# Modulation blocks of a hybrid GLA/HGRN2 layer: 16 of 28 moved from TensorE to VectorE, and the mixer's order and banks changed

### Which function is being tuned?

```python
m = (silu(c) @ w_ada[l] + b_ada[l]).reshape(bsz, 9, d)
mc = (silu(c_ctx) @ w_ada[l] + b_ada[l]).reshape(1, 9, d)
# trunk_layer:
x = residual_post_norm(x, swiglu(modulate(x, m, 0), ffn1_w_in, ffn1_w_out), m[:, 2], 0.5, ...)
xc = residual_post_norm(xc, swiglu(modulate(xc, mc, 0), ffn1_w_in, ffn1_w_out), mc[:, 2], 0.5, ...)
y, _ = token_mixer(modulate(x, m, 1), modulate(xc, mc, 1), ...)
x = residual_post_norm(x, y, m[:, 5], 1.0, ...)
x = residual_post_norm(x, swiglu(modulate(x, m, 2), ffn2_w_in, ffn2_w_out), m[:, 8], 0.5, ...)
# one direction of one head, and the head's output:
o = q_dec @ state + att @ v
o = o * rsqrt(mean(square(o)) + eps) * gain * silu(gate)
```

### What does the change do?

Blocks 20 to 35 of the order, which only the latent stream reads, are no longer multiplied by TensorE: VectorE multiplies each of the eight 128x256 slices by its column of `c_cols` and sums them in `ada_row`. TensorE then turns the row with a product with ones, which also sums over the partitions. The load of the next block waits for VectorE's sum instead of TensorE's product. VectorE's bias step for these blocks moves from the start of a job's work to behind it. In the mixer, the second group's query projection goes to bank 3; the query projection of the third group begins ahead of the last readout of the first group, and it and the next are cut in two with the mean squares between; ScalarE takes both logarithms ahead of the exponentials, and earlier.

```diff
+def for_latent_alone(m):
+    return m >= 20
...
+        def dense_bank(g, name):
+            return 3 if (g, name) == (1, "q") else 2
...
             def ada(m):                                     # GpSimd
-                if m > ADA_FIRST:
+                if m > ADA_FIRST and for_latent_alone(m - 1):
+                    pool.wait_ge(s_ada_row, m - ADA_FIRST)
+                elif m > ADA_FIRST:
                     pool.wait_ge(s_ada_done, m - ADA_FIRST)
...
                     nc.scalar.activation(squares_of(hd), ps[:, ms_bank(g, hd), :], ACT.Ln, bias=eps_rms[:, :],
                                          scale=1.0 / P).then_inc(s_lnms, 1)
+                for hd, _, _ in heads_of(g):
                     act.wait_ge(s_lnms, hd + 1)
...
-                nc.scalar.activation(Q[g % 2], ps[:, 2, :], ACT.Copy, scale=64.0 ** -0.5).then_inc(s_q, 1)
+                nc.scalar.activation(Q[g % 2], ps[:, dense_bank(g, "q"), :], ACT.Copy, scale=64.0 ** -0.5).then_inc(s_q, 1)
...
-                if g and not gla_before:
+                if g:
                     inverse_rms(g - 1)
...
-                if gla_before:
-                    inverse_rms(g - 1)
...
+            def ada_sums(m):                                # VectorE
+                dve.wait_ge(s_ada_loaded, 16 * (m - ADA_FIRST + 1))
+                dve.wait_ge(s_silu_c, 1)
+                ins = nc.vector.tensor_scalar(ada_row[:, :], ada_block[:, 0, :], c_cols[:, 0, 0:1], None, ALU.mult)
+                for k in range(1, KT):
+                    link(ins)
+                    ins = nc.vector.scalar_tensor_tensor(out=ada_row[:, :], in0=ada_block[:, k, :], scalar=c_cols[:, k, 0:1],
+                                                         in1=ada_row[:, :], op0=ALU.mult, op1=ALU.add)
+                ins.then_inc(s_ada_row, 1)
+
             def ada_take(m):
+                if for_latent_alone(m):
+                    ada_sums(m)
+                    return
                 dve.wait_ge(s_ada_done, m + 1 - ADA_FIRST)
                 nc.vector.tensor_copy(ada_row[:, :], ada_row_ps).then_inc(s_ada_row, 1)
...
                         i, idx = JOB[tag, "in", part, j], HID[tag, part, j]
-                        if ada_of(i) is not None:
+                        if ada_of(i) is not None and not for_latent_alone(ada_of(i)):
                             ada_out(ada_of(i))
...
                         between(tag, b)
+                        if ada_of(i) is not None and for_latent_alone(ada_of(i)):
+                            ada_out(ada_of(i))
                         if ada_of(i + 1) is not None:
                             ada_take(ada_of(i + 1))
...
             def ada(m):                                     # TensorE
+                if for_latent_alone(m):
+                    return
...
             def ada_turn(m):
                 pe.wait_ge(s_ada_row, m + 1 - ADA_FIRST)
+                if for_latent_alone(m):
+                    pe.wait_ge(s_ones, 16)
+                    pe.wait_ge(s_ada_out, m - ADA_FIRST)
                 for j in range(2):
-                    ins = nc.tensor.matmul(ada_ps[:, j, :], ada_row[:, j * P:(j + 1) * P], quad_sum[:, :],
-                                           start=True, stop=True)
+                    ins = nc.tensor.matmul(ada_ps[:, j, :], ada_row[:, j * P:(j + 1) * P],
+                                           ones[:, 0:2] if for_latent_alone(m) else quad_sum[:, :], start=True, stop=True)
...
                     if name == "q":
-                        if g:
+                        if g == 1:
+                            pe.wait_ge(s_vev, TT + 4)
+                        elif g:
                             pe.wait_ge(s_gv, heads_of(g)[0][0])
...
                     elif name == "gate0":
                         pe.wait_ge(s_q, g + 1)
+                        if g == 1:
+                            pe.wait_ge(s_gv, 2)
...
-                ins = project(i, P, 0, P, [(2, 0, SEQ, 0)], k0, k1)
+                ins = project(i, P, 0, P, [(dense_bank(g, name), 0, SEQ, 0)], k0, k1)
...
-                dense(nxt, "q")
                 if gla_before:
+                    k0, k1 = (4, 6) if gla else (0, 5)
+                    dense(nxt, "q", k0, k1)
                     mean_squares(g - 1)
+                    dense(nxt, "q", k1, KT)
+                else:
+                    dense(nxt, "q")
                 turn_tails(g, 0)
...
                     readout(g, 1, first)
+                    dense(nxt + 1, "q", 0, 4)
                     readout(g, 1, second)
                     continue
```

More of the change, by code:

```diff
@@ L414, in build @@
         s_ada_out = sem("ada_evacuated")
-        s_ada_row = sem("ada_rows_taken")
+        s_ada_row = sem("ada_rows_or_sums_taken")
         s_ada_turned = sem("ada_rows_turned")
@@ L1126, in ada_out @@
                 dve.wait_ge(s_ada_turned, m + 1 - ADA_FIRST)
-                b = ADA_SEQ[m]
-                bias = cols[:, 2 * b:2 * b + 2].unsqueeze(2).to_broadcast([P, 2, 2])
-                nc.vector.tensor_tensor(mods[:, 2 * b:2 * b + 2, :], ada_ps, bias, ALU.add).then_inc(s_ada_out, 1)
+                b, n = ADA_SEQ[m], 1 if for_latent_alone(m) else 2
+                bias = cols[:, 2 * b:2 * b + 2].unsqueeze(2).to_broadcast([P, 2, n])
+                nc.vector.tensor_tensor(mods[:, 2 * b:2 * b + 2, 0:n], ada_ps[:, :, 0:n], bias, ALU.add
+                                        ).then_inc(s_ada_out, 1)
             def statistics(what, stream, s, i):
@@ L1224, in scale_of @@
                 dve.wait_ge(s_mod, (0, PRE["ctx", 0, TC - 1] + 1, PRE["ctx", 1, TC - 1] + 1)[s])
-                nc.vector.tensor_scalar(scale1[:, :, :], mods[:, 24 * s:24 * s + 8, :], 1.0, None,
+                n = 1 if s == 2 else 2
+                nc.vector.tensor_scalar(scale1[:, :, 0:n], mods[:, 24 * s:24 * s + 8, 0:n], 1.0, None,
                                         ALU.add).then_inc(s_scale, 1)
```

### What did one profiled run look like?

The page is one execution under the profiler, slowest core; times in us unless marked ns, Lnnn a source line. Parts: engine busy times, 40 slices in busy tenths (PEclk is TensorE's granted clock), DMA queues, the critical chain, the costliest instruction groups (busy, mean ns, idle before and its releaser), DMA issues.

```text
span 1466.5 us, 18275 instructions
## 1 busy us (share of the span) xinstructions
PE 1407.5 (96%) x7661; PEld 1157.7 (79%) x7661; DVE 689.6 (47%) x883; ACT 518.7 (35%) x716; POOL 82.3 (6%) x86
## 2 busy tenths in 40 slices
PE   6999999999999999998999999999979999999997
PEld 3777777777789999777877677887769888888885
DVE  6444234333335785453144655667583333433346
ACT  3424211222213546535243434546374231223220
POOL 4000000000000000000010110111000000000000
PEclk9999999999999999999999899999989999999999
DMA  9855545555535665451122111120533422343221
GB/s 298 259 167 155 165 165 173 172 173 165 166 96 135 173 173 154 151 194 48 33 72 54 33 30 44 44 58 18 169 87 91 111 79 80 99 127 91 82 76 58
DMA packets 199105, 172.86 MB, mean 118 GB/s; under 512 B 6362, under 2 KB 166632, under 8 KB 199024
## 3 DMA queue, kind: packets, MB, share of 16 engines
q1 hardware_dynamic: 188968, 133.82, 31.5%
q0 software_dynamic: 9856, 37.78, 7.7%
q10 hardware_dynamic: 200, 0.09, 0.0%
HBM read 169.58 MB, written 2.10 MB: 117 GB/s over the span
## 4 chain that ended last, share of the span: by engine, by line
PE 82%; DVE 7%; ACT 5%; issue 4%; DMA 1%; POOL 0%; ACTq 0%; SPq 0%; DVEq 0%; POOLq 0%
PE ps L1660 24%; PE ps L1661 23%; PE ps L1662 23%; ACT w_hi L711 2%; PE ps L1684 2%; DVE w_lo L1119 1%; PE ps L2081 1%; PE ps L2079 1%; DVE xl L1173 1%; ACT hfull L740 1%; PE ps L2064 1%; DVE xl L1180 1%; PE ps L2028 1%; PE ps L1691 1%; PE ps L1700 1%
## 5 line engine op out<-in xcount | busy, mean ns | idle before, releaser
L1660 PE MATMUL ps<-h_hi,w_lo 128*128 128x512 f32 (+1 forms) x1120 | 396.2, 354 | 9.4 <-DVE h_lo L1166 5.6
L1661 PE MATMUL ps<-h_lo,w_hi 128*128 128x512 f32 (+1 forms) x1120 | 390.1, 348 | 0.0
L1662 PE MATMUL ps<-h_hi,w_hi 128*128 128x512 f32 (+1 forms) x1120 | 389.6, 348 | 0.0
L711 ACT ACTIVATE w_hi<-w_raw 128x2048 fp32r<-128x2048 f32 (+2 forms) x110 | 203.5, 1851 | 379.8 <-PE ps L1662 358.4
L1119 DVE TENSOR_TENSOR w_lo<-w_raw,w_hi 128x2048 fp32r<-128x2048 f32 (+2 forms) x110 | 243.5, 2216 | 197.6 <-ACT w_hi L711 197.4
L1660 PEld LDWEIGHTS ps<-h_hi,w_lo 128*128 128x128 f32 x1120 | 213.0, 190 | 46.4 <-issue 11.3
L1662 PEld LDWEIGHTS ps<-h_hi,w_hi 128*128 128x128 f32 x1120 | 212.8, 190 | 27.8
L1661 PEld LDWEIGHTS ps<-h_lo,w_hi 128*128 128x128 f32 x1120 | 213.2, 190 | 25.5
L1660 PE MATMUL ps<-h_hi,half_lo 128*128 128x512 f32 (+1 forms) x272 | 102.9, 378 | 3.7 <-DVE gate L1521 3.3
L1661 PE MATMUL ps<-h_lo,half_hi 128*128 128x512 f32 (+1 forms) x272 | 98.7, 363 | 0.0
L1662 PE MATMUL ps<-h_hi,half_hi 128*128 128x512 f32 (+1 forms) x272 | 98.5, 362 | 0.0
(11 more groups left out here) (246 smaller groups left out, 1887.6 us busy)
## 6 DMA issues: line engine op xcount, KB each, us to landing
w_raw<-ffn_w_in SPq DMA_DIRECT2D x132, 512.0 KB, 5.2
ada_block<-w_ada POOLq DMA_DIRECT2D x34, 1024.0 KB, 5.9
w_raw<-ffn_w_out SPq DMA_DIRECT2D x60, 512.0 KB, 4.0
half_raw<-w_mix_in SPq DMA_DIRECT2D x48, 256.0 KB, 3.2
w_raw<-w_mix_in SPq DMA_DIRECT2D x8, 512.0 KB, 4.2
w_raw<-ffn_w_out SPq DMA_DIRECT2D x12, 256.0 KB, 4.1
w_raw<-w_mix_out SPq DMA_DIRECT2D x6, 512.0 KB, 5.1
xl<-x SPq DMA_DIRECT2D x4, 512.0 KB, 5.7
```

The costliest lines, as they stand in the source:

```text
L711: nc.scalar.activation(hi, raw, ACT.Copy).then_inc(s_hi[s], 1)
L1660: nc.tensor.matmul(dst, s_low, m_high, start=start, stop=False)
L1661: nc.tensor.matmul(dst, s_high, m_low, start=False, stop=False)
L1662: return nc.tensor.matmul(dst, s_high, m_high, start=False, stop=stop)
```

### What were the times without the change?

| what | value |
|---|---|
| time, median of 3 | 1468.16 us (1467.76 to 1472.41) |
| the profiled execution's own time | 1468.25 us |
| its span in the trace | 1466.5 us |
| TensorE busy (matmul) | 1407.5 us, 96% |
| VectorE busy | 689.6 us, 47% |
| ScalarE busy | 518.7 us, 35% |
| mean granted TensorE clock | 0.986 of full speed |
| chain that ended last | TensorE 82%, VectorE 7%, ScalarE 5%, issue 4% |

### What was predicted before the run?

The prediction took TensorE, busy every microsecond where the blocks are made, as the bound there. Blocks 17.1 us plus mixer 4.5 us gave 21.6 us saved, so 1446.5 us, range 1439 to 1456.

### What happened to the run time?

Run time went down by 1.3%.

| what | before | after |
|---|---|---|
| time, median of 4 | 1467.96 us | 1449.88 us (1448.12 to 1451.53) |
| ratio to before, 95% interval | | 0.9873 (0.9852 to 0.9894) |
| span in the trace | 1466.5 us | 1448.2 us |
| TensorE busy | 1407.5 us | 1390.3 us |
| VectorE busy | 689.6 us | 739.7 us |

The change saves 18.1 us; 21.6 us were forecast. In a second comparison of the same two kernels it saved 21.2 us, with a ratio of 0.9861 (0.9840 to 0.9881).

A forecast was written before the change was run, and what follows sets the result against it.

The forecast's parts named there:

- What leaves a fully busy TensorE leaves the time: First SwiGLU, where modulation blocks are made: TensorE is busy every microsecond at full granted clock, so work removed there saves time.
- The price of one block, 1.07 us by its own busy time: First SwiGLU: one block's products hold TensorE for 1.07 us, while the turn of its row into columns stays.
- The loop of load and sum fits, and nothing TensorE needs is closer than a job away: Moved blocks: sum, issue, landing and sum again take some 10.5 us against 11.6 us left per job, fitting narrowly.
- the way to end slower: Moved blocks: load and sum bind at 14.5 us a block instead of 12.65, about 1493 us; chance of slower 0.04.
- The price of a sum: VectorE, moved blocks: eight chained operations on 128x256 at an estimated 0.45 us each, so 3.6 us a block.
- The mixer, 4.5 us, counted from 6.9 us of waits that would go: Mixer: the other bank removes 3.3 us of waits and earlier mean squares 3.6 us; 4 to 5 us counted.
- ScalarE's new order may push other work back: Mixer: ScalarE's new order may delay other work, so only 4 to 5 us of the 6.9 us were counted.
- The block term: First SwiGLU: sixteen blocks leaving TensorE, at 1.07 us each, save 17.1 us.

### Why was the prediction right in time and direction, with its terms off both ways?

**Main cause.** The kernel got faster because TensorE, which was busy without a gap where the blocks are made (275.4 of 275.4 us from 154.6 to 430.0 us), no longer multiplies sixteen modulation blocks there. With that part alone the time fell by 14.8 us, from 1468.81 to 1454.0 us. The mixer's part alone gave 7.8 us. Together the change gave 18.1 us in one comparison and 21.2 us in another; 21.6 us were forecast.

**What leaves a fully busy TensorE leaves the time: right.** The stretch from the first gate rows to the mixer fell from 590.4 us to 574.8 and 576.5 us in two traces. How much of a stretch is the clock's doing can be estimated from its windows of 4 us: each one's length times what its granted clock lacks of 1.00, summed (the mixer's stretch runs from its first low-rank product to the end, and its clock is summed up to the last large product; low clock while TensorE is idle is counted in, so it is an upper estimate). In us, one trace each:

| kernel | blocks' stretch | low clock | rest | mixer's stretch | low clock | rest |
|---|---|---|---|---|---|---|
| before | 590.4 | 3.4 | 587.0 | 721.5 | 13.6 | 707.9 |
| whole change | 574.8 | 3.4 | 571.4 | 717.0 | 13.7 | 703.3 |
| whole change, second trace | 576.5 | 5.1 | 571.4 | 714.0 | 10.2 | 703.8 |
| blocks' part alone | 577.2 | 5.1 | 572.1 | 721.7 | 13.7 | 708.0 |
| mixer's part alone | 588.5 | 1.7 | 586.8 | 714.0 | 10.2 | 703.8 |
| one term of eight summed | 570.4 | 3.4 | 567.0 | 713.9 | 10.3 | 703.6 |
| takeover three blocks later | 574.4 | 1.7 | 572.7 | 714.0 | 10.2 | 703.8 |
| second group's bank undone | 576.6 | 5.1 | 571.5 | 720.3 | 13.6 | 706.7 |

With the clock taken out, kernels that share a part agree within 0.7 us in its stretch.

**The price of one block, 1.07 us by its own busy time: too small.** In the hidden jobs the distance between two block loads fell from 12.65 to 11.39 us, 1.26 us a block. The timeline of TensorE before the change shows most of the rest. It lies in the matmuls around the products:

```profile
383.80 0.39 PE L1661 MATMUL ps<-h_lo,w_hi 128*128 128x512 f32 x1
384.02 0.39 PE L1662 MATMUL ps<-h_hi,w_hi 128*128 128x512 f32 x1
384.34 1.07 PE L1684 MATMUL ps<-ada_block,c_cols 128*32 128x256 f32 x16
385.34 0.50 PE L1660 MATMUL ps<-h_hi,w_lo 128*128 128x512 f32 x1
385.68 0.40 PE L1661 MATMUL ps<-h_lo,w_hi 128*128 128x512 f32 x1
```

Two ordinary starts in a row are 0.22 to 0.23 us apart. The products start 0.32 us after the matmul before them, and of the two ordinary matmuls behind them the second starts 0.34 us after the first. From 384.02 to 385.68 us it is 1.66 us, where two ordinary steps would be 0.46 us: 1.20 us for the block. The last 0.06 us stays unexplained. Sixteen blocks are worth 16 x 1.26 = 20.2 us, not 17.1. With seven of the eight terms left out, so that nothing waited, the stretch without its low clock was 20.0 us shorter (587.0 to 567.0 us).

**The loop of load and sum fits, and nothing TensorE needs is closer than a job away: wrong at the takeover.** In the hidden jobs it held, with 11.39 us between two loads, where the way to end slower was priced at 14.5 us, and with VectorE waiting 3.1 us per job for other work. At the first moved block it failed. VectorE's timeline there:

```profile
223.65 0.69 DVE L1224 SCALAR_TENSOR_TENSOR xl<-xl,ps 128x512 f32<-128x512 f32 x1
224.25 2.29 DVE L1129 TENSOR_TENSOR w_lo<-w_raw,w_hi 128x2048 fp32r<-128x2048 f32 x1
226.46 0.35 DVE L1134 TENSOR_SCALAR ada_row<-ada_block,c_cols 128x256 f32<-128x256 f32 x1
226.84 3.61 DVE L1137 SCALAR_TENSOR_TENSOR ada_row<-ada_block,c_cols,ada_row 128x256 f32<-128x256 f32 x7
```

TensorE's row for the turn of this block, in the same kernel:

```profile
230.50 0.61 PE L1725 MATMUL ps<-ones,ada_row 128*128 128x2 f32 x4 [3.37 <-DVE ada_row L1137]
```

The job of this block is an output job of 36 matmuls, 8.4 us with its turn. The sum stood in VectorE's queue behind four tiles of output and a weight split, and ended 3.4 us after TensorE wanted it. The next load waited for that sum too, and came 17.7 us behind the one before. Behind the wait the granted clock fell:

```profile
226.00:230.00 4.00, 1.13 (x5) 1.00 0.56 160
230.00:234.00 4.00, 3.50 (x12) 0.65 0.74 207
234.00:238.00 4.00, 4.00 (x18) 0.92 1.01 308
```

Ordinary matmuls there start 0.43 us apart instead of 0.23 us, the level of 1.2 GHz instead of 2.4 GHz, until 234.5 us, which costs about 1.7 us. A low clock stood at this place in all four traces that have the wait of 3.4 us, and in none of the other four. With 4.3 us of waits and these 1.7 us taken off, 20.2 us become 14.2 us; the blocks alone gave 14.8 us. Two runs confirm that this is the cost. With seven of the eight terms left out, the waits for the row vanished and the stretch took 570.4 us; without low clock it is 4.4 us shorter than with all terms (571.4 to 567.0 us), as much as the waits were. With VectorE taking over three blocks later, the waits shrank to 1.6 us and thirteen blocks brought as much as sixteen (574.4 us): the first three still gave some 1.3 us before the clock (572.7 to 571.4 us), which the low clock behind the wait used up. The price of a sum was also underestimated, 3.6 us against the measured 4.0, but that costs nothing where TensorE doesn't wait.

**The mixer, 4.5 us, counted from 6.9 us of waits that would go: right for the waits, too small by the clock behind them.** TensorE's waits for mixer work fell from 11.4 to 6.6 us. Two of the waits before were on the attention's products:

```profile
PE ps L2079 <- issue: 3.2, 4, 1.6
...
PE ps L2079 <- DVE attT L1481: 1.1, 1, 1.1
```

Without low clock the mixer's stretch fell from 707.9 us to between 703.3 and 703.8 us wherever the mixer was changed as a whole, 4.1 to 4.6 us. The rest is clock: 13.6 us of low clock before, about 10.2 us in four of the five traces with the new mixer and 13.7 us in the first trace of the whole change. With the second group's q in a bank of its own TensorE saved not only the wait of 3.3 us: with that bank alone undone the piece from the first low-rank product to the first turned tails took 34.6 us instead of 28.3 us, and the whole kernel 7.6 us more. The granted clock averages 0.90 over the longer piece and 1.00 over the shorter. In the kernel before, the piece took 33.3 us at a clock of 0.95. So this wait cost 4.9 us in one kernel and 6.3 us in the other.

**ScalarE's new order may push other work back: right as far as the traces show.** No run undid it by itself. ScalarE's timeline before the change, at the same place of the program:

```profile
830.21 0.48 ACT L906 ACTIVATE beside_raw<-ps,cols 128x256 f32<-128x256 f32 x1
830.72 0.84 ACT L910 ACTIVATE beside_raw<-beside_raw 128x768 f32<-128x768 f32 x1
```

And after it:

```profile
812.32 0.48 ACT L917 ACTIVATE beside_raw<-ps,cols 128x256 f32<-128x256 f32 x1
813.71 0.69 ACT L958 ACTIVATE squares<-ps,eps_rms 128x512 f32<-128x512 f32 x1 [0.91 <-PE ps L2129]
814.57 0.69 ACT L958 ACTIVATE mT<-ps,eps_rms 128x512 f32<-128x512 f32 x1 [0.17 <-PE ps L2129]
815.15 0.62 ACT L962 ACTIVATE squares<-squares 128x512 f32<-128x512 f32 x1
815.67 0.62 ACT L962 ACTIVATE mT<-mT 128x512 f32<-128x512 f32 x1
816.19 0.83 ACT L921 ACTIVATE beside_raw<-beside_raw 128x768 f32<-128x768 f32 x1
```

The two logarithms and exponentials of the norm (L958, L962) now stand between the absolute value of the decay (L917) and its exponential (L921), which followed at once before. The decay starts 3.4 us later, and VectorE, which makes scans, tails and states from it, works without a gap from 817.94 us:

```profile
817.94 0.96 DVE L1449 TENSOR_TENSOR beside_raw<-beside_hi,beside_raw 128x768 f32<-128x768 f32 x1 [3.96 <-ACT beside_raw L923]
...
831.01 1.11 DVE L1523 SCALAR_TENSOR_TENSOR state<-state,dec,ps 128x128 f32<-128x128 f32 x3
```

The states end at 832.12 us, and TensorE's readout starts at 832.22 us after a wait of 3.2 us, with a low clock behind it. The same wait stood in the run with the mixer's part alone, and in the run with the shared bank back, so neither the blocks nor the bank make it. How much of it ScalarE's order makes is not shown. TensorE also arrives earlier, since its waits of 3.6 us for the two logarithms and of 1.1 us for the attention are gone, and the way from the absolute value of the decay to the end of the states did not grow (19.8 us against 21.4 us before). Net of this wait, the mixer's part still gave 7.5 us in the mixer's stretch (721.5 to 714.0 us).

**Why the sum came out near all the same.** The block term was forecast at 17.1 us and gave 14.8; the mixer term at 4.5 and gave 7.8. The two errors go against each other: 22.6 us by the parts alone, 21.6 by the forecast. That the sum lies so near is luck in part, for neither the takeover nor the clock was in it. The comparison that gave 18.1 us is one whose trace had a further stretch of low clock of some 7 us in the mixer, worth 3.4 us; another trace of the same kernel had none there.

### What carries over to other kernels?

Price what leaves a full engine by the distance between its neighbours, with and without it, not by its own busy time: the matmuls on both sides of the products here started later as well, and a block was worth 1.26 us, not 1.07. When work moves to an engine with time to spare, look at the takeover and at the shortest job rather than at the mean: there a sum that waits its turn in the queue holds up the full engine. Count a wait on TensorE with the low clock that can follow it: a wait of 3.3 us cost 4.9 us here in one kernel and 6.3 us in another. And before two traces are compared by stretches, take each one's low clock out; otherwise 2 to 3 us of it pass for an effect of the change.

### What did the runs show of the hardware?

- The same kernel kept the full clock through 800 to 808 us in one execution and fell to half for some 6.8 us of it in another, with TensorE equally busy in both. That alone moves the time by about 3 us, as much as some of the steps in question. The Trainium skill, "TensorE: Matmul & The Clock Gate", Part 1, says that one kernel runs a different number of matmuls at the low clock at its start from run to run. The two traces agree that the low clock varies between executions, and show more: in the middle of the kernel, with no wait over 0.2 us ahead of it, it came in one and not in the other.
- VectorE's multiply-add with a scalar taken from memory took 485 ns on 128x256 float32 and 1286 ns on 128x1024. A quarter of the long one, 322 ns, was a poor guide. The two rows give 1.04 ns per column and a fixed 218 ns.
- The Trainium skill, "VectorE: DVE Perf Modes", section on the TRN2 errata, gives (N+151)/0.96 ns for the float32 addition of two tensors, an estimate of 424 ns for N = 256. The trace agrees for a subtraction of two tensors of that size, which took 425 ns. The multiply-add took 485 ns, 60 ns more than that plainer neighbour.
